# Decoder trunk on 8 cores: the last down projection by token tile, with all eight weight blocks on chip

**Trace summary.** One profiled execution on the slowest core, in us unless ns is written; L12 is line 12 of the kernel. 1 busy time (PEld: TensorE's weight loads), 2 busy tenths in 40 slices (PEclk: granted clock), 3 DMA queues, 4 the chain that ended last, 5 costly groups with the idle time before them and its releaser, 6 DMA issues.

```text
span 2469.0 us, 37197 instructions; the slowest of 8 cores (2437.2 to 2469.0 us)
## 1 busy us (share of the span) xinstructions
PE 2092.8 (85%) x14360; PEld 1387.6 (56%) x14360; DVE 956.6 (39%) x1711; ACT 652.7 (26%) x1090; POOL 108.3 (4%) x198
## 2 busy tenths in 40 slices
PE   1877987797878753999886799999999999999993
PEld 0555655564646543666543366666666666666661
DVE  4735554425343432673321133333233333322235
ACT  3445534355343521331111132200120021002110
POOL 1000000000000000000000000000000000000000
PEclk9988988899989886999987899999999999999996
DMA  9465666454322287544789944667666666664425
GB/s 227 84 138 138 138 147 112 89 88 78 69 44 52 43 207 154 119 77 93 131 147 168 162 78 96 134 123 145 127 138 130 129 144 129 124 141 86 77 44 138
DMA packets 70957, 289.29 MB, mean 117 GB/s; under 512 B 13166, under 2 KB 26606, under 8 KB 47362
## 3 DMA queue, kind: packets, MB, share of 16 engines
q0 software_dynamic: 33440, 189.46, 45.0%
q1 hardware_dynamic: 37346, 97.45, 13.6%
HBM read 445.42 MB, written 31.18 MB: 193 GB/s over the span
## 4 chain that ended last, share of the span: by engine, by line
PE 70%; DMA 11%; DVE 9%; ACT 5%; issue 4%; DVEq 0%; SPq 0%; ACTq 0%; POOLq 0%
PE ps L1046 18%; PE ps L1027 18%; PE ps L463 8%; PE ps L878 5%; PE ps L1013 5%; PE ps L859 5%; PE ps L471 3%; DMA o_mv<-ost 3%; DMA stg<-xT 2%; DVE xc L1546 2%; DMA X<-xpT 1%; DMA hs<-cv 1%; PE ps L525 1%; DVE xc L1591 1%; DMA hs<-w_cq 1%
## 5 line engine op out<-in xcount | busy, mean ns | idle before, releaser
L1027 PE MATMUL ps<-hq,hs 128*128 128x347 bf16 (+1 forms) x3072 | 453.9, 311 | 0.0
L1046 PE MATMUL ps<-hG,hs 128*128 128x347 bf16 (+1 forms) x3072 | 453.8, 311 | 0.0
L463 PE MATMUL ps<-xn,hs 128*128 128x347 bf16 (+1 forms) x2256 | 374.7, 328 | 47.7 <-DVE rtail L1565 14.6
L1046 PEld LDWEIGHTS ps<-hG,hs 128*128 128x128 bf16 x3072 | 300.4, 98 | 152.7
L1027 PEld LDWEIGHTS ps<-hq,hs 128*128 128x128 bf16 x3072 | 300.4, 98 | 152.7
L463 PEld LDWEIGHTS ps<-xn,hs 128*128 128x128 bf16 x2256 | 228.7, 103 | 178.4 <-issue 53.9
L1466 ACT ACTIVATE hG<-tmp 128x347 bf16<-128x347 f32 (+1 forms) x192 | 94.5, 493 | 693.8 <-DVE tmp L2156 693.7
L2156 DVE SCALAR_TENSOR_TENSOR tmp<-ps,nsum 128x347 f32<-128x347 f32 (+1 forms) x192 | 99.4, 518 | 311.0 <-PE ps L1027 304.6
L2170 DVE TENSOR_TENSOR X<-X,ps 128x347 f32<-128x347 f32 x144 | 74.3, 516 | 228.0 <-PE ps L1046 228.0
L471 PE MATMUL ps<-hs,xn 128*128 128x256 bf16 x1024 | 127.2, 287 | 9.4 <-ACT uc L1124 6.0
L878 PE MATMUL ps<-hq,hs 128*128 128x347 bf16 (+1 forms) x768 | 119.8, 320 | 13.7 <-DMA hs<-w_cq 10.8
(11 more groups left out here) (365 smaller groups left out, 1924.3 us busy)
## 6 DMA issues: line engine op xcount, KB each, us to landing
hs<-w_in POOLq DMA_DIRECT2D x32, 1024.0 KB, 9.1
hs<-w_up POOLq DMA_DIRECT2D x32, 1024.0 KB, 10.3
hs<-w_down POOLq DMA_DIRECT2D x32, 1024.0 KB, 10.6
stg<-xT SPq DMA_DIRECT2D x32, 520.0 KB, 5.4
hs<-ck POOLq DMA_DIRECT2D x16, 1024.0 KB, 11.1
hs<-cv POOLq DMA_DIRECT2D x16, 1024.0 KB, 19.9
Ut<-s_C SPq DMA_DIRECT2D x32, 512.0 KB, 4.8
o_sC<-Ut SPq DMA_DIRECT2D x32, 512.0 KB, 8.4
```

The lines of the kernel that those rows point to most:

```text
L463: t = e.matmul(PS[:, b, 0:n], slot[:, c, j * 128:(j + 1) * 128], xn_[:, c, t0:t0 + n], start=c == 0, stop=c == 15)
L1027: t = e.matmul(PS[:, b, 0:n], slot[:, c, j * 128:(j + 1) * 128], hq[:, c, t0:t0 + n], start=c == 0, stop=c == 15)
L1046: t = e.matmul(PS[:, b, 0:n], slot[:, c, j * 128:(j + 1) * 128], hG[:, c, t0:t0 + n], start=c == 0, stop=c == 15)
```

**Starting point.**

- time, median of 3: 2472.3 us
- the profiled execution's own time: 2470.54 us
- its span, slowest core (core 2): 2469.0 us
- spans of the 8 cores: 2437.2 to 2469.0 us
- TensorE busy: 2092.8 us (85%)
- VectorE busy: 956.6 us (39%)
- ScalarE busy: 652.7 us (26%)
- mean granted clock of the 8 cores: 0.930 to 0.941
- chain that ended last: PE 70%, DMA 11%, DVE 9%, ACT 5%, issue 4%

**Reference program.**

```python
def rmsnorm(x, g):
    xf = x.astype(jnp.float32)
    y = xf * lax.rsqrt(jnp.mean(xf * xf, axis=-1, keepdims=True) + EPS) * g.astype(jnp.float32)
    return y.astype(x.dtype)

def block(x, rg_h, rg_conv, C, n, m, ml_conv, mk, mv, w):
    y, new = mixer(rmsnorm(x, w['g_mix']), rg_h, rg_conv, C, n, m, ml_conv, w)
    x = x + y.astype(x.dtype)
    x = x + cross_attn(rmsnorm(x, w['g_xattn']), mk, mv, w).astype(x.dtype)
    hf = rmsnorm(x, w['g_ffn'])
    x = x + (jnp.square(jax.nn.relu(hf @ w['w_up'])) @ w['w_down']).astype(x.dtype)   # D_FF = 8192
    return x, new
...
y_prompt = rmsnorm(xp, g_final)
y_sample = rmsnorm(xs, g_final)
```

**Patch.** The first three groups stay. In the fourth the down projection goes token tile by token tile, with the output chunks inside, and every tile uses all eight weight blocks. Blocks 0 to 3 stay in the ring `hs`; blocks 4 and 5 go to `Dw[0]` and `Dw[1]`, in the room of the decoding state's buffers, once these are stored; blocks 6 and 7 go to `Dw[2]` and `Dw[3]`, in the room of `hq`, once the last up block is done. Squares and their sums are made chunk by chunk for one tile. A tile's sum over channels is placed after chunk 2 of the next tile on TensorE, its factor after chunk 2 on ScalarE, its scaling at chunks 4 to 11 on VectorE, two chunks at a time; the stores follow in the old order of tiles. The last tile does these things at the end.

```diff
+        p = Plan(nc, off_kv, off_f)
+        Dw = [p.put("Dw", [16, 256], BF16) for _ in range(2)]
+        p = Plan(nc, R12 + 66560, off_t)
+        Dw += [p.put("Dw", [16, 256], BF16) for _ in range(2)]
...
-            for j in range(8):
+            for j in range(8 if g < 3 else 4):
                 plan_h(("dn", g, j), w_dn_d[g * 8 + j])
... tensor_program
-                for jb in range(8):
+                for jb in range(8 if g < 3 else 0):
                     slot, hi = h_in(("dn", g, jb))
...
-            norm_sums("fin")
+            def tile_sum(ti):
+                t0, n = TM[ti]
+                e.wait_ge(DVE.sem, DVE.at("fsum", 15, ti))
+                b = take(("n", "fin", ti), ACT, "n", "fin", ti)
+                e.matmul(PS[:, b, 0:n], onesf[:, :], nsum[:, t0:t0 + n], start=True, stop=True).then_inc(PE.sem, PE.up("n", "fin", ti))
+            for ti, (t0, n) in enumerate(TM):
+                for m in range(16):
+                    if m % 2 == 0 and m < 8:
+                        slot, hi = h_in(("dn", 3, m // 2))
+                    elif m % 2 == 0:
+                        D = in_D[m // 2 - 4]
+                        e.wait_ge(D.sem, D.at())
+                        slot = Dw[m // 2 - 4]
+                    b = take(("dn", 3, m, ti), DVE, "dn", 3, m, ti)
+                    for c in range(16):
+                        if m == 0:
+                            e.wait_ge(ACT.sem, ACT.at("hG", 3, c, ti))
+                        t = e.matmul(PS[:, b, 0:n], slot[:, c, (m % 2) * 128:(m % 2 + 1) * 128], hG[:, c, t0:t0 + n], start=c == 0, stop=c == 15)
+                    t.then_inc(PE.sem, PE.up("dn", 3, m, ti))
+                    if m == 2 and ti > 0:
+                        tile_sum(ti - 1)
+            tile_sum(2)
... scalar_program
-            for m in range(16):
-                e.wait_ge(DVE.sem, DVE.at("X", "fin", m))
-                squares("fin", m)
-            norm_root("fin")
+            def tile_factor(ti):
+                t0, n = TM[ti]
+                e.wait_ge(PE.sem, PE.at("n", "fin", ti))
+                e.activation(nsum[:, t0:t0 + n], PS[:, pacc.bank(("n", "fin", ti)), 0:n], AF.Ln, scale=1.0 / 2048, bias=EPS).then_inc(ACT.sem, ACT.up("n", "fin", ti))
+                e.wait_ge(ACT.sem, ACT.n)
+                e.activation(nsum[:, t0:t0 + n], nsum[:, t0:t0 + n], AF.Exp, scale=-0.5).then_inc(ACT.sem, ACT.up("nf", "fin", ti))
+            for ti, (t0, n) in enumerate(TM):
+                for m in range(16):
+                    e.wait_ge(DVE.sem, DVE.at("dn", 3, m, ti))
+                    if m > 0:
+                        e.wait_ge(DVE.sem, DVE.at("fsum", m - 1, ti))
+                    e.activation(sqf[:, t0:t0 + n], X[:, m, t0:t0 + n], AF.Square).then_inc(ACT.sem, ACT.up("fsq", m, ti))
+                    if m == 2 and ti > 0:
+                        tile_factor(ti - 1)
+            tile_factor(2)
... vector_program
-            for m in range(16):
-                for ti, (t0, n) in enumerate(TM):
+            def tile_sum(m, ti):
+                t0, n = TM[ti]
+                e.wait_ge(ACT.sem, ACT.at("fsq", m, ti))
+                if m == 0:
+                    e.tensor_copy(nsum[:, t0:t0 + n], sqf[:, t0:t0 + n]).then_inc(DVE.sem, DVE.up("fsum", m, ti))
+                else:
+                    e.wait_ge(DVE.sem, DVE.at("fsum", m - 1, ti))
+                    e.tensor_tensor(nsum[:, t0:t0 + n], nsum[:, t0:t0 + n], sqf[:, t0:t0 + n], ALU.add).then_inc(DVE.sem, DVE.up("fsum", m, ti))
+
+            def tile_out(m, ti):
+                t0, n = TM[ti]
+                if m == 0:
+                    e.wait_ge(ACT.sem, ACT.at("nf", "fin", ti))
+                e.scalar_tensor_tensor(X[:, m, t0:t0 + n], X[:, m, t0:t0 + n], prm[:, P_GFIN + m:P_GFIN + m + 1], nsum[:, t0:t0 + n], op0=ALU.mult, op1=ALU.mult).then_inc(DVE.sem, DVE.up("y", ti, m))
+            for ti, (t0, n) in enumerate(TM):
+                for m in range(16):
                     e.wait_ge(PE.sem, PE.at("dn", 3, m, ti))
                     e.tensor_tensor(X[:, m, t0:t0 + n], X[:, m, t0:t0 + n], PS[:, pacc.bank(("dn", 3, m, ti)), 0:n], ALU.add).then_inc(DVE.sem, DVE.up("dn", 3, m, ti))
-                DVE.note("X", "fin", m)
-                if m > 0:
-                    add_squares("fin", m - 1)
-            add_squares("fin", 15)
-
-            for ti, (t0, n) in enumerate(TM):
-                e.wait_ge(ACT.sem, ACT.at("nf", "fin", ti))
-                for m in range(16):
-                    e.scalar_tensor_tensor(X[:, m, t0:t0 + n], X[:, m, t0:t0 + n], prm[:, P_GFIN + m:P_GFIN + m + 1], nsum[:, t0:t0 + n], op0=ALU.mult, op1=ALU.mult).then_inc(DVE.sem, DVE.up("y", ti, m))
+                    if m > 0:
+                        tile_sum(m - 1, ti)
+                    if ti > 0 and 4 <= m < 12:
+                        tile_out(2 * (m - 4), ti - 1)
+                        tile_out(2 * (m - 4) + 1, ti - 1)
+                tile_sum(15, ti)
+            for m in range(16):
+                tile_out(m, 2)
... gpsimd_program
             for i in range(NF, len(HL)):
+                if at[i] == ("dn", 3, 0):
+                    for t in out_U:
+                        e.wait_ge(t.sem, t.at("last"))
+                    for k in range(2):
+                        e.dma_start(out=Dw[k][:, :, :], in_=w_dn_d[28 + k]).then_inc(in_D[k].sem, in_D[k].up(by=16))
+                        in_D[k].note()
                 load_h(i)
+            e.wait_ge(PE.sem, PE.at("h", HI[("up", 3, 7)]))
+            for k in range(2, 4):
+                e.dma_start(out=Dw[k][:, :, :], in_=w_dn_d[28 + k]).then_inc(in_D[k].sem, in_D[k].up(by=16))
+                in_D[k].note()
```

More of the change, by code:

```diff
@@ L176, in build_program @@
         in_V = [tally("in_V%d" % i) for i in range(2)]
+        in_D = [tally("in_D%d" % i) for i in range(4)]
         out_U = [tally("out_U%d" % i) for i in range(2)]
@@ L2344, in sync_program @@
             store_half(31)
+            for t in out_U:
+                t.note("last")
             for ti, (t0, n) in enumerate(TM):
```

**After the run.** The edit saved 1.0% of the run time.

The changed kernel takes 2446.18 us (median of 4 runs), the one before beside it 2470.23 us: a ratio of 0.9895, 95% interval 0.9872 to 0.9918, which is about 26 us less. One execution of the changed kernel (2671.18 us), in which four cores showed a lower granted clock, is in that median but not in the ratio, and the others took 2441.33 to 2447.68 us. The profiled execution took 2441.33 us, its slowest core (core 1) 2439.8 us; the eight cores lie between 2419.4 and 2439.8 us.

The account below looks back on a forecast made before the run. The prediction took the tail as bound by stores: 26 us saved, minus 2.6 for two sums over channels and 1 for block waits, gives 22.5 us net, so 2449.8 us, range 2442 to 2461.

Parts of the forecast that it names:

- the tail is bound by the stores at 251 GB/s: Behind the fourth down projection's last product: DMA engines 0.99 busy for 34 us storing 8.5 MB, VectorE needing only 24 us.
- Last product to first scaling: After the last product: third-width add, square and sum, one sum over channels, factor and hand-overs, together 5 us.
- The four scalings ahead of the first store: In the tail, after the factor: four scalings at 0.5 us each, 2 us.
- The last tile's stores with what is behind them: At the kernel's end: 2.8 MB of stores at 251 GB/s, 11.3 us, and 1 us to finish.
- the forecast tail: From the last product to the core's end: 19.5 us, 26 less than before.
- The two sums over channels among the products: In the fourth down projection: two sums interrupt TensorE's products, 1.3 us each, 2.6 together.
- Waiting for blocks: Three blocks loaded after the last up block land at 11, 21, 32 us, needed about 15, 30, 35; 1 us allowed.
- The rival case: Three late loads take 19.9 us each, last at 60; TensorE waits 25 us, about 2475 us; chance of slower 0.03.
- VectorE keeping up under the products: In the fourth down projection: VectorE has about 2.1 us of work per chunk that takes TensorE 2.4.

**Why the prediction was right.**

**Outcome.** The forecast was 22.5 us less, 2449.8 us; measured were 2446.2 us and a ratio of 0.9895 (0.9872 to 0.9918), about 26 us less. The main cause of the gain: behind the last product stand only one tile's norm, scalings and stores. The products of the fourth down projection take what they took before (113.30 us on the slowest cores), and the tail, the time from a core's last product to its end, falls from 45.7 to 16.5 us there, and from 44.2 to 17.0 on the average of the cores. That is 27.2 less on average, minus 1.2 us for two sums over channels that now stand among the products: 26 us. This is worked out from the tails, not read off the ends of the cores: the moment at which the last product ends differs by up to 7.5 us between executions of the same code up to there (on the average of the cores 2410.9 us in the kernel before, and 2418.4 in that kernel with two thirds of its stores left out; 2413.7 in the changed kernel).

**What each part is worth.** With norm sums and factors of two tiles under the products, but all scalings and stores at the end, the average tail was 37.8 us, 6.4 less than before. With these scalings under the products too and only the stores held back, it was 33.9, another 3.9 less. Letting the stores go gave the last 16.9. The times agree: 0.9972, 0.9961 and 0.9895 of the time before; the first two aren't separated by their intervals, the third is. The new order and its loads, with the whole norm left at the end, gave 1.0015 (0.9999 to 1.0032): they enable the rest and are worth nothing by themselves.

**The step "the tail is bound by the stores at 251 GB/s" was too simple.** It took the average over 34 us for a rate. Storing alone, a core reached 359 GB/s; while its neighbour (0 and 1, 2 and 3, 4 and 5, 6 and 7) stored too, each had about 190 to 240. On the slowest core of before, 15 us at 212 (neighbour storing) and 19 us at 281 (neighbour done, with a slow rise) make up the 34. VectorE writes a scaled chunk of one tile (128 x 347 x 4 bytes, 178 KB) in 0.49 us (48 in 23.6), which is about 360 GB/s too, so on a core whose neighbour was quiet the scalings and the stores kept step: 354 GB/s over 15 us. With two thirds of the stores simply left out of the kernel before, its average tail fell only from 44.2 to 36.8 us: 7.4 of the 27.2 us. The stores are worth 16.9 us only once the scalings are under the products.

The Trainium skill ("HBM Reference", Specifications (TRN2)) says that the two cores of a domain share its bandwidth. The traces agree in kind. It says further that each of two streaming cores gets about 358 GB/s; here two storing cores had about 210 each, and the measurement decides. Whether that comes from their being stores or from their rows of 1,388 bytes, no run here shows.

**The terms of the sum.**

- Last product to first scaling: forecast 5 us, measured 4.6. The third-width sum, square and sum in that chain took 0.52, 0.50 and 0.53 us, the factor 0.97, and the sum over channels 0.83 where 1.3 was forecast.
- The four scalings ahead of the first store: forecast 2 us, measured 2.1.
- The last tile's stores with what is behind them: forecast 12.3 us, measured 9.7, since they ran at 358 GB/s. With that the tail was 16.5 us, not 19.5; this is the largest miss. (The terms of the forecast tail add up to 19.3, not 19.5, a slip of 0.2 us.)
- The two sums over channels among the products: forecast 2.6 us, measured 1.16. The price of 1.3 us each was read where TensorE had idled for 4.6 us and was granted half its clock; among products it is 0.58.
- Waiting for blocks: forecast 1 us, measured none. Of the three blocks that could only be loaded behind the last up block, the first landed 2.5 us ahead of its use on the slowest core (1.6 on the tightest), and the last about 11 ahead. The forecast had them land one after the other, 11, 21 and 32 us behind the up block; they were issued 3.2 to 4.2 us behind it, overlapped while the core moved 213 to 218 GB/s, and landed after 11.6, 17.7 and 21.9 us. The rival case, with 19.9 us for each in turn and 25 us of waiting, didn't occur.
- VectorE keeping up under the products: as forecast; no wait of TensorE for a bank shows in the fourth projection of any core.

The misses in the tail, the sums and the waiting have one sign and add up to about 5.4 us on the slowest core (3 + 1.4 + 1). The ratio of the times, over several executions of each kernel, gives 3.5 us more gain than forecast; so part of the 5.4 may belong to the two executions that were profiled, whose slowest cores lie 29.2 us apart (2469.0 and 2439.8).

**What to carry to other kernels.**

When a phase ends in a reduction over the whole output and then a store of it, turn the last product's loops so that complete tiles come out early, if its weights fit on chip: what stays behind the last product is then one tile's share. Move computation and stores together: leaving out two thirds of the stores took 7.4 us from the tail, moving only norm and scalings 10.3, moving all of it 27.2. Take a store rate from short windows on neighbouring cores, not from the mean of a tail, and the price of a small matmul from a place with the clock that it will have.

**What the runs showed of the hardware.**

Two neighbouring cores that store at once halve each other's rate nearly: in the kernel before, core 3 fell from 345 to 239 and then 190 GB/s when core 2 began (the 190 holds the end of core 3; until 2448 us it is 205 to 225), with a DMA share of 0.98 to 1.12 in these windows. The tails of the kernel before were equal within each pair (40.5 and 40.3; 45.7 and 45.4; 41.1 and 41.3; 50.1 and 49.2 us) and longest where the pair's stores overlapped most: by the issues and spans of the profile about 8, 18, 9 and 28 us, if the cores' records start together. With only the last tile stored, all eight tails were 36.4 to 37.1.

The sums over channels cost by what TensorE did before. In the kernel before, the windows around them (us, engines, granted clock, DMA share, GB/s) show the clock:

```profile
2423.00:2428.00 5.00, 0.39 (x4) 0.09 (x1) 2.91 (x3) 1.07 (x1) 0.00 (x0) 0.75 0.00 0
2428.00:2432.00 4.00, 3.75 (x6) 1.76 (x6) 0.00 (x0) 1.08 (x3) 0.00 (x0) 0.50 0.00 0
```

TensorE idled 4.6 us after its last product, was granted 0.50 (1.2 GHz), and three sums took 3.82 us, 1.27 each. Among the products of the changed kernel, at 1.00 (2.4 GHz), a sum takes 0.58. The last one, after 2.6 us of idling and still at 1.00 while it ran (2425.90 to 2426.73), took 0.83 us, so the clock is not the whole difference between 0.58 and 1.27. The Trainium skill ("TensorE: Matmul & The Clock Gate", Part 1) has these two levels and says that the one granted depends on how busy TensorE has been recently; the trace agrees.
